# Sums of weighted keys and scores as rows in four column tiles, turned back, in an mLSTM cell

### What does this kernel compute?

```python
def _mlstm_chunk(carry, inp):
    ...
    s = jnp.einsum('bhtd,bhsd->bhts', q, k) * jnp.exp(d - m_t[..., None])
    w_inter = jnp.exp(m_inter - m_t)
    num = jnp.einsum('bhts,bhse->bhte', s, v) + w_inter[..., None] * jnp.einsum('bhtd,bhde->bhte', q, c_st)
    den = jnp.sum(s, axis=-1) + w_inter * jnp.einsum('bhtd,bhd->bht', q, n_st)
    h = num / jnp.maximum(jnp.abs(den), jnp.exp(-m_t))[..., None]
    ...
    c_new = decay[..., None, None] * c_st + jnp.einsum('bhs,bhsd,bhse->bhde', w_row, k, v)
    n_new = decay[..., None] * n_st + jnp.einsum('bhs,bhsd->bhd', w_row, k)
```

### What does the change do?

The key sums are made before the `Cp` products: four products with a small stationary `pick` (its column 8 is ones, the rest zero) write 32 rows each, in four column tiles of the same bank, and one product with `tmask` adds the samples' sums to rows 0 to 7. ScalarE copies the bank to `srow`, four transposes turn it back after the `Cp` products, and VectorE adds the four partial sums. The score sums are made likewise with a stationary of ones, before the numerators, and turned back ahead of the last of these. The part of `P` below the diagonal blocks is cleared once.

```diff
+    srow = sb("srow", [128, AD])
+    pick = sb("pick", [128, 32])
...
+        def turn_sums(key):
+            sums, sums_full = open_at(pe, k, key, SUMS)
+            for ft in range(HF):
+                m = pe.transpose(sums[:, 128 * ft:128 * ft + 128], srow[:, 128 * ft:128 * ft + 128], k.ident[:, :])
+            m.then_inc(sums_full, 1)
...
             sums, sums_full = open_at(pe, k, ("nn", h), SUMS)
+            for j in range(NT):
+                pe.matmul(sums[32 * j:32 * j + 32, :], pick[:, :], kw[:, j, :], start=True, stop=j > 0)
+            pe.matmul(sums[0:SB, :], k.tmask[0:S, :], kw[0:S, NT, :], start=False, stop=True).then_inc(sums_full, 1)
             for ft in range(HF):
                 if ft % 2:
                     sample_state(pe, h, ft // 2, ft // 2 + 1)
                 b, full = open_bank(pe, k, ("Cp", h, ft))
                 for j in range(NT):
-                    keys = kw[:, j, 128 * ft:128 * ft + 128]
-                    m = pe.matmul(b[:, :], keys, vt[:, j, :], start=j == 0, stop=j == NT - 1)
-                    pe.matmul(sums[:, ft:ft + 1], keys, k.ones[:, 0:1], start=j == 0, stop=j == NT - 1)
+                    m = pe.matmul(b[:, :], kw[:, j, 128 * ft:128 * ft + 128], vt[:, j, :], start=j == 0, stop=j == NT - 1)
                 m.then_inc(full, 1)
-                n = pe.matmul(sums[:, HF + 8 * ft:HF + 8 * ft + 8], kw[0:S, NT, 128 * ft:128 * ft + 128], k.tmask[0:S, :],
-                              start=True, stop=True)
-            n.then_inc(sums_full, 1)
+            turn_sums(("nT", h))
...
-            sums, sums_full = open_at(pe, k, ("den", h), SUMS)
+            sums, sums_full = open_at(pe, k, ("rows", h), SUMS)
+            for j in range(NT):
+                m = pe.matmul(sums[32 * j:32 * j + 32, :], k.ones[:, 0:32], P[:, j, :], start=True, stop=True)
+            m.then_inc(sums_full, 1)
             for i in range(NT):
+                if i == NT - 1:
+                    turn_sums(("den", h))
                 b, full = open_bank(pe, k, ("num", h, i))
                 for j in range(i + 1):
                     rows = P[:, j, 128 * i:128 * i + 128]
                     m = pe.matmul(b[:, :], rows, vt[:, j, :], start=j == 0, stop=j == i)
-                    n = pe.matmul(sums[:, i:i + 1], rows, k.ones[:, 0:1], start=j == 0, stop=j == i)
                 m.then_inc(full, 1)
-            n.then_inc(sums_full, 1)
...
+        def keep_rows(key):
+            b, free = full_bank(act, k, key)
+            act.activation(srow[:, :], b[:, :], ACT.Copy).then_inc(free, 1)
...
             mask(h, 0)
+            keep_rows(("nn", h))
             mask(h, 1)
...
             if h == AH - 1:
                 mask(h, 4)
+            keep_rows(("rows", h))
...
+        st.then(dve.memset(pick[:, :], 0.0))
+        for j in range(1, NT):
+            dve.memset(P[:, j, 0:128 * j], 0.0)
+        st.then(dve.memset(pick[:, SB:SB + 1], 1.0))
...
-            b, free = full_bank(dve, k, ("nn", h))
-            nn = b[:, HF:9 * HF].rearrange("p (f c) -> p f c", c=8)
-            dve.tensor_copy(nP[:, HF * h:HF * h + HF], b[:, 0:HF])
+            b, free = full_bank(dve, k, ("nT", h))
+            turned = b.rearrange("p (f j r) -> p f j r", f=HF, j=NT)
+            nn = turned[:, :, 0, 0:SB]
+            dve.reduce_sum(nP[:, HF * h:HF * h + HF], turned[:, :, :, SB], axis=AX.X)
...
             b, free = full_bank(dve, k, ("den", h))
-            st.then(dve.tensor_scalar(rr[:, 0, :], b[:, 0:NT], -1.0, None, ALU.mult))
-            st.then(dve.tensor_tensor(rr[:, 0, :], rr[:, 0, :], b[:, 0:NT], ALU.max))
+            st.then(dve.reduce_sum(rr[:, 1, :], b.rearrange("p (i j r) -> p i j r", i=NT, j=NT)[:, :, :, 0], axis=AX.X))
             dve.sem_inc(free, 1)
+            st.then(dve.tensor_scalar(rr[:, 0, :], rr[:, 1, :], -1.0, None, ALU.mult))
+            st.then(dve.tensor_tensor(rr[:, 0, :], rr[:, 0, :], rr[:, 1, :], ALU.max))
```

### Where does the old version spend its time?

One profiled execution on the slowest core, in us unless ns is written; L12 is line 12 of the kernel. 1 busy time (PEld: TensorE's weight loads), 2 busy tenths in 40 slices (PEclk: granted clock), 3 DMA queues, 4 the chain that ended last, 5 costly groups with the idle time before them and its releaser, 6 DMA issues. The chain is left out here.

```text
span 1582.8 us, 24467 instructions
## 1 busy us (share of the span) xinstructions
PE 1438.3 (91%) x9493; PEld 1050.9 (66%) x9493; DVE 676.1 (43%) x1388; ACT 465.3 (29%) x1108; POOL 176.9 (11%) x229
## 2 busy tenths in 40 slices
PE   6999489999998499999795999999999999999877
PEld 5888365656564299876674999888666555555555
DVE  1543333747564733515721332005032545445646
ACT  4111132423231322424421231122102333333433
POOL 4000031222130000000002210100000000010020
PEclk9999689999999699999897999996999999999998
DMA  6110025676777733232853323003130313141421
GB/s 179 54 54 0 6 80 187 206 246 201 236 246 250 265 107 107 70 107 72 307 190 103 99 79 121 1 6 107 54 103 26 104 48 107 64 107 55 115 74 57
DMA packets 92744, 182.03 MB, mean 115 GB/s; under 512 B 10023, under 2 KB 24003, under 8 KB 91427
## 3 DMA queue, kind: packets, MB, share of 16 engines
q1 hardware_dynamic: 89382, 163.76, 31.4%
q0 software_dynamic: 3248, 16.72, 3.2%
HBM read 133.82 MB, written 54.95 MB: 119 GB/s over the span
## 5 line engine op out<-in xcount | busy, mean ns | idle before, releaser
L1934 PE MATMUL ps<-xnT,wring 128*64 128x256 f32 (+1 forms) x1536 | 184.0, 398 | 1.3 <-PEq L2637 1.3
L1934 PEld LDWEIGHTS ps<-xnT,wring 128*64 128x64 f32 x1536 | 112.0, 138 | 64.3 <-issue 6.2
L367 PE MATMUL ps<-xnT,wring 128*128 128x288 f32 (+1 forms) x512 | 122.3, 401 | 1.0 <-PEq L2796 1.0
L962 DVE SCALAR_TENSOR_TENSOR wring<-wring,nbw,ps 128x512 f32<-128x512 f32 x128 | 87.0, 741 | 64.4 <-PE ps L672 64.3
L367 PEld LDWEIGHTS ps<-xnT,wring 128*128 128x128 f32 x512 | 99.3, 195 | 21.1 <-ACT xnT L287 1.1
L2386 ACT ACTIVATE P<-ps,nmx 128x128 f32<-128x128 f32 (+3 forms) x128 | 66.3, 522 | 121.5 <-DVE nmx L2414 121.4
L1307 PE MATMUL ps<-wh,xl 128*128 128x512 f32 x224 | 88.9, 397 | 0.0
L1138 PE MATMUL ps<-xh,wh 128*128 128x256 f32 (+1 forms) x256 | 75.2, 294 | 10.9 <-DVE wl L1171 10.9
L2414 DVE TENSOR_REDUCE nmx<-ps 128x1 f32<-128x128 f32 (+3 forms) x128 | 56.9, 486 | 62.7 <-PE ps L2244 56.6
L1139 PE MATMUL ps<-xl,wh 128*128 128x256 f32 (+1 forms) x256 | 74.8, 292 | 0.0
L1140 PE MATMUL ps<-xh,wl 128*128 128x256 f32 (+1 forms) x256 | 74.3, 290 | 0.0
(11 more groups left out here) (465 smaller groups left out, 2807.5 us busy)
## 6 DMA issues: line engine op xcount, KB each, us to landing
wring<-in_state_C_dram SPq DMA_DIRECT2D x32, 1024.0 KB, 6.2
out_dram<-wring SPq DMA_DIRECT2D x32, 1024.0 KB, 8.2
wring<-in_a_w_up_dram SPq DMA_DIRECT2D x8, 2048.0 KB, 8.8
wring<-in_b_w_in_dram SPq DMA_DIRECT2D x8, 2048.0 KB, 9.5
wring<-in_a_w_down_dram SPq DMA_DIRECT2D x4, 2048.0 KB, 8.0
craw<-in_cache_kv_dram SPq DMA_DIRECT2D x64, 128.0 KB
arena<-in_cache_kv_dram SPq DMA_DIRECT2D x32, 256.0 KB, 3.8
arena<-in_cache_win_dram SPq DMA_DIRECT2D x8, 1024.0 KB, 6.0
```

The lines of the kernel that those rows point to most:

```text
L367: m = pe.matmul(b[:, 0:t1 - t0], w[:, kt, 128 * m4:128 * m4 + 128], k.xnT[:, kt, t0:t1], start=kt == 0, stop=kt == KD - 1)
L962: dve.scalar_tensor_tensor(out=c, in0=c, scalar=nbws[:, h % 2, 2 * S + s:2 * S + s + 1], in1=b[:, :], op0=ALU.mult, op1=ALU.add).then_inc( ...
L1934: m = pe.matmul(b[64 * par:64 * par + 64, 0:t1 - t0], w[:, kt, x:x + DH], k.xnT[:, kt, t0:t1], start=kt == 0, stop=kt == KD - 1)
```

### How long did it take before?

| what | before |
|---|---|
| median of three runs | 1582.45 us |
| profiled execution, its own time | 1584.48 us |
| its span | 1582.8 us |
| TensorE busy | 1438.3 us (91%) |
| VectorE busy | 676.1 us (43%) |
| ScalarE busy | 465.3 us (29%) |
| mean granted TensorE clock | 0.948 |
| products of one column for the keys, L755 | 128 instructions, 17.8 us busy |
| products of one column for the scores, L777 | 80 instructions, 11.1 us busy |

### Did it help?

New time over old: 0.9977, so close to no change.

| what | before | after |
|---|---|---|
| median of ten runs each | 1583.72 us | 1579.62 us |
| ratio of the two, 95% interval | | 0.9977 [0.9968, 0.9985] |
| profiled execution, its own time | 1584.48 us | 1580.33 us |
| its span | 1582.8 us | 1578.6 us |
| TensorE busy | 1438.3 us | 1427.1 us |

The median of before is that of more runs, made beside those of after. TensorE was relieved by 11.2 us, and the program gained about 4. The forecast of 11 us, with a range of 1567.5 to 1577.5 us, missed.

What follows compares the result with a forecast made beforehand. TensorE was taken to bound the mLSTM cell, busy 71.39 of a head's 72 us. Per head 6.7 us removed, 4.0 added: 11 to 12 us for four, less small losses, about 11 us; 1571.5 us, range 1567.5 to 1577.5.

Steps and rivals of the forecast that it cites:

- What TensorE saves: mLSTM cell, per head: 6.7 us of products removed, 4.0 us added, net 2.7 to 3.1 us; 11 to 12 us for four.
- the tiles run side by side: Added sum products in the cell: four column tiles overlap, 1.06 us for all four, 2.1 us for a head's two sets.
- The slower outcome: Cell's four tiles run one after another, 3.5 us a set; 8.9 us added against 6.7 removed, about 1591 us; slower 0.03.
- The ScalarE copies and the small VectorE steps: Cell: two row copies fall where ScalarE waits for TensorE; one more VectorE step before the normalisation, under 1 us in all.
- What the transfers take: State transfers: head period still covers a head's stores and loads; about 1.5 us behind the last head's 4.45 us wait lost.
- the lost term: Last head: about 1.5 us saved behind TensorE's 4.45 us wait for a state only lengthens that wait.
- The milder alternative: State transfers in the cell: the DMA queue takes most of the gain, 1579 us; no chance of its own given.

### Why was the prediction wrong?

The main cause of the small gain is the queue that carries the sample states from and to HBM. It took back most of what TensorE saved: TensorE was busy for 11.2 us less. With each store of a state cut to half, the same change makes the kernel 14.2 us faster (1577.06 to 1562.86 us); with full stores it is 4.1 us (1583.72 to 1579.62 us). The difference, 10.1 us and good to some microseconds, is what the full stores take.

**What TensorE saves: right.** The forecast was that dropping 26 one-column products and four eight-column ones, and adding two sets of products in four column tiles with eight transposes, leaves 2.7 to 3.1 us less for a head, 11 to 12 us for the four. From one head's score products to the next's it is 75.1 us after 77.8 us, 2.7 us less. A product of 512 columns without its partner takes 0.88 us, as read from the score products. A tile set takes 1.06 us and four transposes 0.60 us.

**That the tiles run side by side: right.** The slower outcome, the tiles of a set one after another in 3.5 us, did not come.

**The ScalarE copies and the small VectorE steps that the change adds: right in size.** The score sums wait for one more VectorE reduction of 0.17 us. With half stores the cell in the trace is 11.0 us shorter with the change than without it, so nothing the change added eats a visible part.

**What the transfers take: wrong, and the failed step.** The prediction said that the head period still covers a head's stores and loads with less room, and that only about 1.5 us, saved behind a wait of 4.45 us in the last head, is lost. For the first three heads the first half is true: they run at the shorter period without a wait for a state. But there was no room left: eight states at the 9.3 us of a load and a store without pauses are 75 us, and the period is 75.1 us. The queue's pauses were not slack that could be used up one for one. A store that goes out after a pause runs alone, and the load behind it can go 4.3 us later; without the pause the store overlaps the previous load, and the next load goes 8.2 to 10.5 us later. The traces have the exchange, in the 360 us around the cell: 10.8 us less waiting for VectorE, 10.1 us more waiting for stores. The last load went only 1.8 us earlier, counted from the cell's start, where TensorE was 7.1 us ahead. In the last head, which asks for the fourth and fifth state right behind the third and for the rest soon after, the queue ran without a pause, a load every 9.3 us, and three states came late, 13.2 us of waits where there had been 6.3. From the scores of the last head to the next stage the kernel took 7.6 us longer and gave back the 7.1 us gained till then. With half stores the change makes the same stretch 3.4 us shorter (90.2 to 86.8 us). So the lost term was sized 1.5 us and was about 11 us in this stretch of the traces, and 10.1 us by the medians above.

Three more runs bear this out. Removing most of the one-column products and adding nothing, which relieves TensorE by 13.0 us, more than the change does, gained 5.4 us only. Giving TensorE the numerators to do while the last head's states come started them 19.6 us earlier and left the time at 1580.22 us; the waits moved to later states. Halving the stores of the last head alone took 7.4 us from the kernel before, as much as halving all of them, but left the change worth 5.0 us: in the changed kernel full stores of the heads before hold the last head's loads up as well. How the loss divides between the two, these runs don't tell.

**The waits also cost clock.** In the changed kernel TensorE's granted clock is 0.68 of full speed from 480 to 500 us, around two of the waits, where before it was 0.95, and 0.66 from 520 to 530 us around the last one, where before it was 0.74; over 480 to 530 us, which holds every wait for a state in both kernels, it is 0.76 with the change and 0.86 without. The level it falls to is 1.2 GHz, half of 2.4: the products of a state take 1.93 us there and 1.06 us before the waits. The last state's products up to the next transposes took 5.7 us (521.89 to 527.60) and 3.1 us before the change (526.69 to 529.79), as that stretch ran at the full level then. The Trainium skill, "TensorE: Matmul & The Clock Gate", section "HAM oscillation — how this bites in real kernels", describes just this: waits for transfers between bursts of products send the engine back to the lower clock. The trace agrees: behind the waits of 5.23 and 5.38 us the products of a state took 1.94 and 1.93 us.

**The milder alternative named in the prediction is what happened.** It gave 1579 us for the case that the DMA queue takes most of the gain. It was left outside the range, which ended at 1577.5 us, although the mean DMA share of 0.70 in one head and the wait of 4.45 us had both been read from the trace before. The mean share did not show that the queue is a chain in which each load stands behind a store.

**What stays open: where the 4 us that are left lie.** In this pair of traces the cell is 0.5 us longer, not shorter; the changed program is 2.8 us ahead when the cell begins and gains 1.8 us behind it, in code that is the same. In all eight traces the cell begins between 200.8 and 205.4 us, with the same code ahead of it. The places at which the granted clock falls ahead of the cell differ (0.66 from 160 to 180 us before the change, 0.76 after), but they don't put the starts in order: with 0.83 there, one kernel begins the cell at 203.5 us. The four kernels with the change begin it 2.3 us earlier on average than the four without (201.8 and 204.1 us), but one without it begins at 202.5 us. Outside the cell the traces with the change take 1231.5 to 1235.1 us, those without 1235.1 to 1237.0. Whether that is chance or comes from the change in some way, these runs don't tell.

### What carries over to other kernels?

An engine that is 99% busy in its stage can still hand its saving to a queue that is nearly as long: before pricing a saving, follow the queue's own waits, and ask at what interval it can serve when it never pauses: here 9.3 us for a state, eight states in 75 us, against a head's period of 77.8 us before and 75.1 us after. A pause in a chain of dependent transfers is not slack in full, because the transfer behind a pause runs alone and fast; here 10.8 us less of pauses came with 10.1 us more of waiting for stores. Look first at the place where requests stand closest together, the last head here, and test by making the transfers smaller with and without the change: the difference of the two differences is what the queue takes.

### What did the runs show of the hardware?

Four float32 products of 512 columns, each on 32 stationary columns in a column tile of its own, take 1.06 us together, where one on the full width takes 0.88 us. A float32 product with one moving column costs 0.21 us when its stationary block of 128 columns is loaded for it. A store of 1 MB from SBUF to HBM lets its successor go after 4.3 us when alone (4.3 to 4.5 us from the second head on) and after 8.2 to 10.5 us when it is issued 0.5 us behind a load of 1 MB. A stage with the same code ahead of it began at times up to 4.5 us apart in eight traces of eight kernels.
